# Feed forward of an encoder layer: two passes of nine token tiles in place of three passes of six

## The edit

The number of passes goes from 3 to 2, so a pass has 9 tiles (1152 tokens), in three chunks of 384 tokens. `hT` is loaded by chunk and by half of the features, six loads for a pass in place of eight by feature tile over all of the pass's tokens; in the first pass the first four weight slices are issued between the first four of these. The number of `r1q` buffers stays at four.

```diff
-        NP = 3
+        NP = 2
         NH = NTOK // NP
         NTT = NH // 128
-        CH = ((0, 512), (512, 256))
+        CH = ((0, 384), (384, 384), (768, 384))
...
-        h_in = [sem("ffn_hT%d" % k) for k in range(KT)]
+        h_in = [[sem("ffn_hT%d_%d" % (c, k2)) for k2 in range(2)] for c in range(3)]
...
                 def load_h(p):
-                    if p >= 2:
-                        sp.wait_ge(gu, 2 * NC_ * NJ * (p - 1))
-                    for k in range(KT):
-                        sp.dma_start(out=hT[p % 2][:, k, :], in_=dr["hT"][:, k, p * NH:(p + 1) * NH]).then_inc(h_in[k], 16)
-                        if p == 0 and k < 4:
-                            load_w(k)
+                    for c, (c0, cn) in enumerate(CH):
+                        for k2 in range(2):
+                            ks = slice(4 * k2, 4 * k2 + 4)
+                            sp.dma_start(out=hT[p % 2][:, ks, c0:c0 + cn],
+                                         in_=dr["hT"][:, ks, p * NH + c0:p * NH + c0 + cn]).then_inc(h_in[c][k2], 16)
+                            if p == 0 and c < 2:
+                                load_w(2 * c + k2)
...
-                                    if j == 0 and c == 0 and g == 0:
-                                        pe.wait_ge(h_in[kt], 16 * (p + 1))
+                                    if j == 0 and g == 0 and kt % 4 == 0:
+                                        pe.wait_ge(h_in[c][kt // 4], 16 * (p + 1))
...
-                        pe.wait_ge(am, unit(p, NJ - 1, n // 4) + 1)
+                        pe.wait_ge(am, unit(p, NJ - 1, n // 3) + 1)
```

## The program it belongs to

```python
h = LN1(alpha * x + mix)              # (tokens, 1024)
g, up = split(h @ w_gate_up)          # w_gate_up (1024, 2*2816)
f = (silu(g) * up) @ w_down           # w_down (2816, 1024)
y = LN2(alpha * h + f)
```

## The kernel as it stood

| | us |
|---|---|
| time, median of 3 | 1153.11 (lowest 1151.2) |
| the profiled execution: its time / its span | 1152.33 / 1150.8 |
| TensorE, gate and up of pass 1 / 2 / 3: from first to last start | 583.8 to 731.4 / 791.2 to 906.3 / 967.9 to 1082.9 |
| TensorE's one wait within the down part of pass 1 / 2 / 3, for `d_z` (L1701) | 2.65 / 2.77 / 2.72 |
| TensorE busy over the span | 953.4 (83%) |
| last down matmul starts | 1142.6 |
| gain rows (`d_G`, `d_B`) all landed, ScalarE begins in the feed forward | 605.9 |
| TensorE goes on after its wait for the first `actT` | 610.8 |

### Its profile

One profiled execution on the slowest core, in us unless ns is written; L12 is line 12 of the kernel. 1 busy time (PEld: TensorE's weight loads), 2 busy tenths in 40 slices (PEclk: granted clock), 3 DMA queues, 4 the chain that ended last, 5 costly groups with the idle time before them and its releaser, 6 DMA issues. The chain is left out here.

```text
span 1150.8 us, 22570 instructions; the slowest of 8 cores (1136.1 to 1150.8 us)
## 1 busy us (share of the span) xinstructions
PE 953.4 (83%) x8708; PEld 539.0 (47%) x8708; DVE 519.8 (45%) x898; ACT 387.1 (34%) x573; POOL 254.1 (22%) x213
## 2 busy tenths in 40 slices
PE   1559895888887988785529889999999999999997
PEld 1237553544544535444205445544656534665543
DVE  6897735654654744646202113254213244223254
ACT  5575436253464463344303113111113111113120
POOL 2253004080142240412001002132002143001142
PEclk9866677899898997996759889999999999999999
DMA  9931006747228326533088985412654511664021
GB/s 214 232 82 44 34 1 115 176 83 167 87 39 196 94 39 161 121 103 99 37 210 153 205 163 143 96 55 95 161 129 106 133 55 67 157 144 98 14 73 73
DMA packets 175975, 128.22 MB, mean 111 GB/s; under 512 B 144960, under 2 KB 156992, under 8 KB 175360
## 3 DMA queue, kind: packets, MB, share of 16 engines
q1 hardware_dynamic: 166352, 103.95, 32.4%
q0 software_dynamic: 9520, 22.84, 14.0%
HBM read 125.54 MB, written 35.86 MB: 140 GB/s over the span
## 5 line engine op out<-in xcount | busy, mean ns | idle before, releaser
L1638 PE MATMUL d_gb<-d_hT,d_wgu 128*128 128x512 bf16 (+1 forms) x2112 | 353.9, 330 | 34.1 <-DMA d_wgu<-wgu_nat 19.0
L1638 PEld LDWEIGHTS d_gb<-d_hT,d_wgu 128*128 128x128 bf16 x2112 | 208.0, 99 | 180.2 <-issue 48.8
L1740 DVE TENSOR_TENSOR d_actT<-d_gb,d_sgq 128x512 bf16<-128x512 f32 (+1 forms) x132 | 73.4, 558 | 291.8 <-PE d_gb L1638 248.0
L1650 PE MATMUL d_gb<-d_wdn,d_actT 128*128 128x512 bf16 x792 | 173.6, 382 | 8.1 <-DVE d_z L1701 8.1
L1672 ACT ACTIVATE d_sgq<-d_gb 128x512 bf16<-128x512 f32 (+1 forms) x132 | 64.4, 490 | 265.0 <-PE d_gb L1638 256.7
L1650 PEld LDWEIGHTS d_gb<-d_wdn,d_actT 128*128 128x128 bf16 x792 | 77.7, 98 | 102.9 <-issue 11.8
L501 PE MATMUL ACC<-tT,w_inb 128*128 128x512 bf16 (+1 forms) x288 | 75.3, 422 | 27.9 <-ACT a_uprev L806 6.4
L1771 POOL TENSOR_TENSOR d_r1q<-d_r1q,d_B 128x1024 f32<-128x1024 f32 x18 | 42.3, 2348 | 235.0 <-DVE d_r1q L1692 235.0
L691 PE MATMUL ACC<-w_outb,catT 128*128 128x512 bf16 x288 | 72.9, 399 | 13.6 <-DVE catT L1312 6.8
L483 PE MATMUL TP<-identb,xb 128*128 128x128 bf16 x416 | 39.6, 258 | 48.1 <-ACT xb L767 34.8
L1680 ACT ACTIVATE d_z<-d_z,d_nmr,d_rstd 128x1024 f32<-128x1024 f32 x17 | 21.1, 1241 | 144.6 <-DVE d_nmr L1713 144.6
(11 more groups left out here) (190 smaller groups left out, 1197.2 us busy)
## 6 DMA issues: line engine op xcount, KB each, us to landing
d_wgu<-wgu_nat SPq DMA_DIRECT2D x132, 256.0 KB, 4.0
wgu_nat<-w_gate_up POOLq DMA_DIRECT2D x32, 352.0 KB, 6.4
z_sc<-xr SPq DMA_DIRECT2D x18, 512.0 KB, 9.0
d_r1q<-z_sc SPq DMA_DIRECT2D x18, 512.0 KB, 5.2
xt<-xprev SPq DMA_DIRECT2D x16, 512.0 KB, 18.6
xt<-xmain SPq DMA_DIRECT2D x16, 512.0 KB, 6.1
xr<-xmain SPq DMA_DIRECT2D x16, 512.0 KB, 4.6
y_main<-d_yo SPq DMA_DIRECT2D x16, 512.0 KB, 2.8
```

The source lines that it names most:

```text
L1638: ins = pe.matmul(gu_bank(u, g)[:, 0:cn], lhsT=wgu[b][:, kt, g * 128:(g + 1) * 128], rhs=hT[p % 2][:, kt, c0:c0 + cn], start=kt == 0, stop ...
L1650: ins = pe.matmul(gq[6 + h][:], lhsT=actT[:, j, n * 128:(n + 1) * 128], rhs=wdn[:, j, h * 512:(h + 1) * 512], start=j == 0, stop=j == NJ - 1)
L1740: dv.tensor_tensor(out=actT[:, j, c0:c0 + cn], in0=gu_bank(u, 1)[:, 0:cn], in1=sgq[u % 2][:, 0:cn], op=ALU.mult).then_inc(am, 1)
```

## Expected

TensorE was taken to bound the feed forward with its work unchanged, so only waits could move the time: 1153.1 - 12 - 0.5 + 4.6 + 14.5 = 1159.7 us. Predicted 1159 us, range 1149 to 1171.

## Timing with the edit

New time over old: 1.0095, so slower.

The change makes the kernel about one per cent slower: 1166.47 us in the median of 8 runs (lowest 1161.38) against 1155.23 before (8 runs, lowest 1148.62). The ratio of after to before is 1.0095, with a 95% interval of 1.0065 to 1.0125. (Some executions of either kernel are disturbed, with the cores of a die at a lower clock; the ratios leave them out, the medians do not.)

What follows compares the result with a forecast made beforehand.

Steps and rivals of the forecast that it cites:

- The down parts, step by step: Down matmuls: TensorE waits on a 12.6 us residual-tile loop against 9.55 a tile; 22.6 us in place of 8.1, 14.5 more.
- The first pass: Gate and up, first pass: slices last 1.5 times as long for the same bytes; 12 us of 14 go away.
- The start: Before steady gate and up: gain rows land 3.7 us later behind larger hT, three units hold 0.9 us less work; 4.6 added.
- One change of phase less: Between down matmuls and the next pass's gate and up: one change fewer, 0.5 us gained.
- The way it could have been over 2% slower: Down loop loads take 5.2 us, 8 times 1.2, and first-pass waits stay, 12 more: 1181 us; over 2% slower had chance 0.08.

## Afterwards

### Why the prediction was right

The prediction said slightly slower, within 2%: 1159 us, range 1149 to 1171, by adding 14.5 us in the down parts and 4.6 at the start and taking away 12.5 in gate and up. Measured: 1166.5 us in the median and 11.0 us more than before by the ratio (7.5 to 14.4), where the sum had 6.6. The time lies within the range and the main mechanism was the forecast one, but the change itself was forecast too small: 6.6 lies under the measured interval.

**The main cause** of the slower time is a loop in the down part. The load of a residual tile stands behind the store of an earlier tile in SyncE's program, that store waits for an addition of VectorE, and VectorE's own next tile stands behind the product with the loaded tile. One round takes 12.9 us (1088.34 to 1101.24 in the chain of waits), while TensorE needs 9.5 us for a tile. Each pass has its first four residual tiles ready; every further one but the first goes through the loop, one in a pass of six tiles and four in a pass of nine, so three rounds before and eight after. TensorE waits in the end because the PSUM bank that it needs is free only when VectorE has added the residual. What shows it: with nothing changed but the load issued ahead of the store, the down parts of the two passes fell from 198.8 to 171.2 us and the kernel from 1.0095 to 0.9853 of the time before; the same edit in three passes took only 11.5 us from them. The down parts grew by 16.3 us through the change, and the edit takes all of it away again.

**The down parts, step by step.** Forecast: four waits of 2.7 to 2.9 us in a pass, 11.3, so 22.6 in place of 8.1. (By its own terms the round was 8.3, 3.0 and 1.4, so 12.7 and not 12.6, and 12.6 less 9.55 gives waits of 3.05 us and not 2.9; with these the term would have been 1 to 1.5 us larger.) Measured: 19.1 us of waits, as the mean of the cores, so 11.0 more and not 14.5. But the down parts also ran 5.3 us longer outside the waits, mostly because the granted clock fell after some of them, which the forecast had left out (on the slowest core slower matmuls behind waits make up 8.1 of the 9.4 us that the down parts took beyond the waits and the 171.0 of a kernel without them). Within the loop a slow tile costs nothing (after a tile of 11.34 us the next wait is only 1.55, and the tiles start 12.9 us apart as the round has it), but slow tiles behind the last wait do. The round was a little longer as well, 12.8 to 12.9. Waits and clock together give 16.3: the mechanism was right, the size 1.8 short, and that near by some luck: the waits were forecast 3.5 too long and the clock at nothing.

**The first pass.** Forecast: 12 us gained, since slices of 1152 tokens take 1.5 times as long for the same bytes. The mechanism held: in the stretch where DMA had stood at a share of 1.03 it stood at 0.71, and TensorE ran through. The size did not: 12 was drawn from the slowest core, where the first pass lost 14.8 us against a later one. In the mean of the cores the loss had been 10.2, and it became 1.9: 8.3 gained. This is the largest miss, 3.7 us, and it is an error of reading: a figure of one core used for all. With `w_down` loaded half as fast and three passes kept, that loss fell to 0.6 and the kernel was 0.84% faster than before, so it is enough to load `w_down` more slowly, and no change of the passes is needed for it. The forecast gave full DMA engines as the reason of the lost time. That is not the whole of it: with `w_down` spread there was still a stretch of 20 us with a share of 1.03, and TensorE was busy 19.90 us of it.

**The start.** Forecast: the gain rows of LayerNorm land 3.7 us later behind the larger `hT`, and three units of 384 tokens are 0.9 us less work than 512, 256 and 512: 4.6. Measured: the gain rows were ready 3.4 us later (35.2 us after the end of the front part for 31.8, means of the cores), and TensorE goes on 38.6 us after that end, where it had been 35.5, so 3.0 and with the 0.9 3.9 us. Not all of it is the larger `hT`: with three passes, chunks of 384 and `hT` loaded by chunk, so with no more bytes ahead of them, the gain rows were already ready at 33.1 and TensorE went on at 36.5. The larger `hT` thus gives some 2.1 us where 3.7 were forecast; the cores lie up to 6 us apart, so this split is rough. With the wait for the gain rows moved behind the first silus, the first pass was 9.3 us shorter and the kernel 8 us faster.

**One change of phase less,** from down matmuls back to gate and up. Forecast: 0.5 gained. It gave nothing (0.2 us the other way): the wait for the first `actT` of a later pass was 1.26 us once where it had been 0.53 twice. With three passes and chunks of 384 the same 1.26 stood in each, so it belongs to the chunks: three units of 1152 tokens in place of 1280 until TensorE has to wait for VectorE.

**The chunks.** The forecast had no term for them but the 0.9 us at the start. With three passes kept and only chunks and loads by chunk changed, the kernel took 1157.7 us, ratio 1.0044 (1.0028 to 1.006), and its stages 5.3 us more than before: 0.5 at the start, 3.6 in gate and up, 1.2 in the down parts. So of the 11.9 us of the whole change nearly half stands already without the longer passes; these add 15.1 in the down parts and take 8.7 from gate and up. Why the down parts took 1.2 more at the same waits is open.

**The way it could have been over 2% slower** (loads of 5.2 us in the loop, the first pass's waits unchanged) did not come: the loads of the loop took 4.1 to 4.3 us in the chain of the slowest core and at most 4.9 in those of the others, and the two waits for weights in the middle of the first pass went.

### What to carry to other kernels

Before a stage is made longer, count what is prefetched for it: with four buffers ready, a stage of six tiles met the latency of the refill once and one of nine four times, so longer passes paid out of a flaw that short ones hid. On a queue that is worked in order, issue the load that frees the next step ahead of the store that waits for a computation; here this was an edit of four lines and was worth 2.4% of the changed kernel and 1.3% of the one before. And where a gain comes from a less crowded stretch of transfers, try to thin out the transfers themselves first: moving the triggers of the loads of `w_down` took 9.6 us from the first pass, where two passes took 8.3.

### What the runs showed of the hardware

**A wait of 3 us can cost more than itself.** After a wait of 2.79 us in the second down part after the change, the weight loads start 0.43 us apart from 1090.31 to 1093.66 (granted clock 0.50 from 1091 to 1093), where the pace of the unbroken down part is 0.216 us (85.63 us for 396): 512 columns at 1.2 and at 2.4 GHz. The rows are from the timeline:

```profile
1090.31 0.15 PEld L1651 LDWEIGHTS d_gb<-d_wdn,d_actT 128*128 128x128 bf16 x1 [0.18 <-issue]
1090.74 0.15 PEld L1651 LDWEIGHTS d_gb<-d_wdn,d_actT 128*128 128x128 bf16 x1 [0.28 <-issue]
...
1093.66 6.36 PEld L1651 LDWEIGHTS d_gb<-d_wdn,d_actT 128*128 128x128 bf16 x30 [0.22 <-issue]
```

After 2.72 and 2.95 us on the same core the pace stayed (tiles of 9.66 us), after 2.99 (11.34) and after 2.23 (three tiles in 30.34 for 28.65) it did not, so the length of the wait alone doesn't tell. In the mean the down parts lost 8.7 us beyond their 19.1 us of waits, against the 171.0 us of a kernel without waits. The Trainium skill, "TensorE: Matmul & The Clock Gate", Part 1, tells of the same two levels and calls the half rate the default that activity releases; the trace agrees with the levels.

**DMA engines showed full at 200 GB/s, but that alone did not stop TensorE.** In 20 us of the first pass before the change the share stood at 1.03 with 204 GB/s, and TensorE was busy 15.62 us. Most packets of that kernel were short (144960 of 175975 under 512 bytes). With `w_down` spread, 60 us at 184 GB/s and a share of 0.89 left TensorE busy 59.68 us, and the 20 us within them at 227 GB/s and a share of 1.03 left it busy 19.90. So a full share alone does not tell whether the transfer that TensorE waits for comes late. The Trainium skill, "DMA: Bandwidth & Descriptors", Specifications, asks for transfers of 512 bytes and up for line rate. Low rates at full share agree with that, but no run here changed the length of the runs.

**VectorE stood still behind GpSimd.** From the timeline of VectorE and GpSimd in the kernel with two passes and the load ahead of the store:

```profile
1066.32 2.36 POOL L1789 TENSOR_TENSOR d_yo<-d_z,d_G 128x1024 f32<-128x1024 f32 x1 [1.80 <-ACT d_z L1683]
1067.38 2.38 DVE L1695 TENSOR_TENSOR d_r1q<-d_r1q,d_G 128x1024 f32<-128x1024 f32 x1 [1.43 <-ACT d_r1q L1662]
...
1088.61 1.22 DVE L1695 TENSOR_TENSOR d_r1q<-d_r1q,d_G 128x1024 f32<-128x1024 f32 x1 [3.32 <-ACT d_r1q L1662]
```

The product takes 1.22 us alone and 2.38 when it starts under GpSimd's product. It ends at 1069.76, 1.1 us after GpSimd's does (1068.68), as if it had only then begun. The Trainium skill, "SBUF — State Buffer", Terms and "SBUF: two separate sides", says that the two engines share one pair of ports as an exclusive lock, which binds VectorE when both its inputs lie in SBUF and GpSimd reads there too; these rows agree. In the changed kernel the product mostly ran free (1.23 us in the median of its 18, and in the rounds at 1087.20 and 1100.10), so this was no part of the loss.
